# The mLSTM stage of a four-block kernel in another order: rounding beside the taps, roots and normals, and the output chunks head by head

## The chip, the cores and the metric

One core of a Trainium2 chip runs the whole program in one launch. The metric is the device time of one execution in microseconds (us); lower is better. Engines: PE (TensorE, matrix products), DVE (VectorE), ACT (ScalarE), POOL (GpSimd) and SP (SyncE, which here only issues DMAs).

## The reference, cut to what matters

Four blocks follow each other on x (256 tokens, 1024 channels, fp32): an attention mixer with MLP, a second one with MLP, the mLSTM mixer, and a sparse-attention mixer. The change lies wholly in the mLSTM mixer. Cut down:

```python
x_in, z = split(rmsnorm(x) @ w_in, 2)           # 1024 -> 2 x 2048
conv = sum(x_pad[:, tap:tap + S] * conv_w[tap] for tap in range(4))
x_conv = silu(conv + conv_b)
q, k = headwise(x_conv, w_q), headwise(x_conv, w_k)   # blocks of 4 channels
v = headwise(x_in, w_v)
i_pre, f_pre = split(concat(q, k, v) @ w_if + b_if, 2)
hh = mlstm(q, k, v, i_pre, log_sigmoid(f_pre))  # 4 heads of 512
hn = (hh - mean) * rsqrt(var + eps) * ln_w      # per token and head
x = x + ((hn + skip * x_conv) * silu(z)) @ w_out      # 2048 -> 1024
```

## The kernel before, in words

All weights come as 137 chunks of 1 MB, `[128, 2048]` fp32, through a ring of four slots. Each chunk takes four steps in four queues. SP loads it into `raw` (`load_chunk`, line 148; it waits until the chunk four before has been subtracted). ACT rounds it to the short form `w_hi` (`round_chunk`, L158; it waits until PE has used the chunk four before). DVE subtracts, `w_lo = raw - w_hi` (`rest_chunk`, L162; it waits for ACT's round). PE multiplies three times for each product (L192 to L194: high by high, low by high, high by low). `round_for(act, c)` and `rest_for(dve, c)` deal with chunk c + 3, so the number in a call is three below that of the chunk. Each engine runs its instructions strictly in the order in which the code issues them, by hand, and semaphores join the queues. So an instruction that waits holds up all that stand behind it on its engine.

The mLSTM stage (class `Mlstm`) takes 16 input chunks, `c0` on, and 8 output chunks, `o0 = c0 + 16` on. An input chunk gives 256 channels as two tiles of 128 channels by 256 tokens. Chunks 0 to 7 are x, 8 to 15 are z. Lap n over the x chunks does this:

- PE: the chunk's products (`in_whole`, 48 matmuls), then the small block products of chunk n - 2 (`tiles`: keys L1583, values L1591), and in two of the laps the scores of a head (L1606). For chunks 8 and 9 the tiles of chunks 6 and 7 stand in the middle of the chunk.
- DVE: `keep_x(n)` (L1860) takes the result out of its bank, then comes a subtraction `rest_for`, then `taps(n)` (L1875, six operations: taps 1 to 3 of the convolution on two tiles).
- ACT: `tap0(n)` (L1741, tap 0, needs `keep_x(n)`), `silu_c(n - 1)` (L1747, needs `taps(n - 1)`), `keep_tiles(n - 2)` (L1751 and L1755, empties banks 4 to 6 for the next tiles), `round_for(c0 + n)`.
- POOL: `build`, the block-diagonal factors (`ml_bdm`, `ml_bdv`) of the next tiles.

Then come gates, scores and weights; z chunks are taken out by `keep_z` (L1865) on DVE and get their silu on ACT (`silu_z`, L1760). The heads are finished in pairs. DVE takes statistics of the head values (`statistics`, L1932 to L1938), ACT the square root (`root`, L1779), then both normalise (`normals`, L1944 to L1949, and `normal`, L1774). PE turns the result back (`turn_y`, L1660), DVE mixes in the skipped branch (`mix`, L1956), POOL multiplies by silu(z) (L1549), and ACT and DVE split the product into a high and a low part (`high`, L1789, and `keep_low`, L1962). The last eight chunks are the output projection from these parts; DVE adds each half of the 1024 columns to `xres` (`add`, L2042) and ACT takes its squares (`square`, L797) for the next stage's norm.

Of the kernel before, what the change touches and what calls it, by code (L numbers as in the profile page):

```python
# [36 lines left out]
ML_HEADS, ML_INNER = 4, 2 * D  # L37
# [51 lines left out]
def build(nc, x, chunks, small_in, const_in, even_in, ml_in, nsa_in, fnorm_in, out):  # L89
# [55 lines left out]
    chunk_used = sem("chunk_used")  # L145
# [25 lines left out]
    def round_for(act, c):  # L171
        c += AHEAD
        if c < N_CHUNKS:
            round_chunk(act, c, c // RING, c % RING, c < RING)

    def rest_for(dve, c):
        c += AHEAD
        if c < N_CHUNKS:
            rest_chunk(dve, c, c % RING)
# [543 lines left out]
    N_G = D // WIDE  # L723
# [595 lines left out]
    for i in range(8):  # L1319
# [3 lines left out]
        if i < 4:  # L1323
            g = i // 2
# [118 lines left out]
    class Mlstm:  # L1443
# [219 lines left out]
        def pe(self, pe):  # L1663
            c0, inp = self.c0, self.inp
# [53 lines left out]
            pe.wait_ge(self.z_kept.sem, self.z_kept.at(self.N_X))  # L1718
            pe.wait_ge(self.mixed.sem, self.mixed.at(self.after(1, 1)))
            for n in range(N_G * ML_HEADS):  # L1720
                g, hd = divmod(n, ML_HEADS)
                c = self.o0 + n
                pe.wait_ge(lo_ready, c + 1)
                if g == 0:
                    pe.wait_ge(self.y_lo_done.sem, self.y_lo_done.at(self.after(hd, 1)))
                for t in range(TT):
                    last = wide_half(pe, c, t, bank[2 * g + t][:, :], self.y_hi, self.y_lo,
                                     range(hd * ML_HEAD_TILES, (hd + 1) * ML_HEAD_TILES), hd == 0, hd == ML_HEADS - 1)
                    if (n, t) == (0, 0):
                        self.turn_y(pe, 2, 1)  # L1730
                        self.turn_y(pe, 3, 1)
                    if hd == ML_HEADS - 1 and t == 0:
                        last.then_inc(self.t0_done.sem, 1)
                last.then_inc(chunk_used, 1)
# [56 lines left out]
        def act(self, act):  # L1791
            c0, o0, f = self.c0, self.o0, self.forget
            self.inp.act(act, 1)
            self.before.stats.square(act, 1, self.before.added)
            self.stats.factor_act(act)
            round_for(act, c0)
            act.wait_ge(self.rows_done.sem, self.rows_done.at(1))
            act.activation(self.rows[:, :], bank[4][:, 0:S], ACT.Copy).then_inc(self.rows_kept.sem, 1)
            for n in range(self.N_X):
                self.tap0(act, n)  # L1800
                if n >= 1:
                    self.silu_c(act, n - 1)
                if n >= 2:
                    self.keep_tiles(act, n - 2)
                if n >= 1:
                    round_for(act, c0 + n)
            self.silu_c(act, 7)
            self.keep_tiles(act, 6)
            round_for(act, c0 + 8)
            self.silu_z(act, 0)  # L1810
            self.keep_tiles(act, 7)
            round_for(act, c0 + 9)
            f.act(act)
            round_for(act, c0 + 10)
            for hd in range(ML_HEADS):
                self.exp(act, hd)
            act.wait_ge(self.em_in.sem, self.em_in.at(1))
            act.activation(self.em[:, :, :], self.em[:, :, :], ACT.Exp, scale=2.0).then_inc(self.em_ready.sem, 1)
            round_for(act, c0 + 11)
            self.keep(act, 0)  # L1820
            self.keep(act, 1)
            self.skip(act, 0)
            round_for(act, c0 + 12)
            self.keep(act, 2)
            self.keep(act, 3)
            for n in range(1, 5):
                self.silu_z(act, n)
            round_for(act, c0 + 13)
            self.skip(act, 1)
            self.root(act, 0)  # L1830
            self.normal(act, 0)
            self.normal(act, 1)
            self.silu_z(act, 5)
            round_for(act, c0 + 14)
            self.skip(act, 2)
            self.high(act, 0, 0)
            self.high(act, 1, 0)
            self.skip(act, 3)
            self.silu_z(act, 6)
            round_for(act, c0 + 15)  # L1840
            self.root(act, 1)
            self.normal(act, 2)
            self.normal(act, 3)
            self.high(act, 0, 1)
            self.high(act, 1, 1)
            self.silu_z(act, 7)
            for hd, part in self.TURNS[4:]:
                self.high(act, hd, part)
            for n in range(N_G * ML_HEADS):
                round_for(act, o0 + n)  # L1850
                if n == ML_HEADS:
                    self.out_stats.square(act, 0, self.added)
            self.out_stats.square(act, 1, self.added)

# [108 lines left out]
        def dve(self, dve):  # L1965
# [9 lines left out]
            dve.wait_ge(self.rows_kept.sem, self.rows_kept.at(1))  # L1975
            for n in range(self.N_X):
                self.keep_x(dve, n)
                if n >= 2:
                    rest_for(dve, c0 + n - 1)
                self.taps(dve, n)  # L1980
            rest_for(dve, c0 + 7)
            dve.wait_ge(self.wc_ready.sem, self.wc_ready.at(1))
            self.keep_z(dve, 0)
            rest_for(dve, c0 + 8)
# [18 lines left out]
            self.keep_z(dve, 4)  # L2003
            rest_for(dve, c0 + 12)
            self.statistics(dve, 0)
            self.statistics(dve, 1)
            rest_for(dve, c0 + 13)
            self.normals(dve, 0)
            self.keep_z(dve, 5)
            self.mix(dve, 0, 0)  # L2010
            self.statistics(dve, 2)
            self.mix(dve, 1, 0)
# [4 lines left out]
            self.statistics(dve, 3)  # L2017
            self.mix(dve, 0, 1)
            self.mix(dve, 1, 1)
            self.normals(dve, 1)  # L2020
            self.keep_low(dve, 0, 1)
            self.keep_low(dve, 1, 1)
            rest_for(dve, c0 + 15)
            self.keep_z(dve, 7)
            for hd, part in self.TURNS[4:]:
# [2 lines left out]
                self.keep_low(dve, hd, part)  # L2028
            for n in range(N_G * ML_HEADS):
                rest_for(dve, o0 + n)  # L2030
                if n == ML_HEADS:
                    self.add(dve, 0)
            self.add(dve, 1)

        def add(self, dve, g):
            for t in range(TT):
                if t == 0:
                    dve.wait_ge(self.t0_done.sem, self.t0_done.at(g + 1))
                else:
                    dve.wait_ge(chunk_used, self.o0 + (g + 1) * ML_HEADS)  # L2040
                res = xres[:, t, g * WIDE:(g + 1) * WIDE]
                dve.tensor_tensor(res, bank[2 * g + t][:, :], res, ALU.add).then_inc(self.added.sem, 1)  # L2042

# [611 lines left out]
    for b in range(2):  # L2655
        for g in range(GROUPS):
            n = b * GROUPS + g
# [306 lines left out]
def wide_chunks(w, places=None):  # L2964


    k, n = w.shape
    rows = WIDE_KT * P
    if places is None:
        places = [(s, r) for s in range(0, n, WIDE) for r in range(0, k, rows)]  # L2970
    return [w[r:r + rows, s:s + WIDE].reshape(WIDE_KT, P, WIDE).transpose(1, 0, 2).reshape(P, CHUNK)
            for s, r in places]


def lay_out(a):
# [12 lines left out]
    chunks += wide_chunks(a["w_out_odd"][0], [(0, 0), (half, 0), (0, half), (half, half)])  # L2988
    chunks += column_chunks(a["w_up"][1]) + wide_chunks(a["w_down"][1])
    chunks += column_chunks(a["ml_w_in_2"][0])  # L2990
    chunks += wide_chunks(a["ml_w_out_2"][0], [(g * half, hd * half) for g in range(2) for hd in range(ML_HEADS)])
    wn = a["nsa_w_in_2"][0]

    starts = [0, 256, 512, 768] + [1536, 2048, 1024, 1280, 1792, 2304] + [2560 + CW * n for n in range(4)]
# [63 lines left out]
```

## Time and profile before

| what | value |
|---|---|
| time, median of 3 (lowest to highest) | 1066.98 us (1065.24 to 1067.98) |
| profiled execution: its own time, its span | 1066.98 us, 1065.1 us |
| PE busy | 1009.4 us, 95% |
| PE weight load busy | 848.8 us, 80% |
| DVE busy | 645.3 us, 61% |
| ACT busy | 550.3 us, 52% |
| POOL busy | 123.1 us, 12% |
| mean granted clock of PE over the span | 0.985 |
| DMA | 150.38 MB, mean 141 GB/s |

Busy time overlaps between the engines. A weight load overlaps matmuls, and consecutive instructions of one engine overlap a little, so the step from the start of one to the start of the next is somewhat less than its duration. Times in the trace count from the start of the span. The granted clock is a share of full speed; 1.00 is 2.4 GHz and 0.50 is 1.2 GHz. The mLSTM stage lies between about 620 and 808 us, and its output projection begins at 759.

### The profile page before, as it was taken

The numbers are of one execution on the slowest core, as the hardware profiler recorded it, in microseconds if no ns is written. First come the engines' busy times: TensorE is split into PE (matmuls) and PEld (weight loads), VectorE is DVE, ScalarE is ACT, GpSimd is POOL, SyncE is SP. The second block draws the span as 40 slices with busy tenths as digits, with TensorE's granted clock in tenths as the row PEclk, the third lists the DMA queues.
The fourth block names the chain that finished last, engine by engine and source line by source line (L and its number), as shares of the span: only waits on it lengthen the run. The fifth ranks groups of instructions, "written<-read, shape, count | busy, mean of one in ns | idle before, by whom it ended". The sixth has DMA issues, their size and how long they took to land. (4 is left out here: it accounts for less than half of the span.)

```text
span 1065.1 us, 15094 instructions
## 1 busy us (share of the span) xinstructions
PE 1009.4 (95%) x5936; PEld 848.8 (80%) x5936; DVE 645.3 (61%) x1142; ACT 550.3 (52%) x928; POOL 123.1 (12%) x160
## 2 busy tenths in 40 slices
PE   5998999999999999999999999999898999969995
PEld 4865788888887776888888899998687999956675
DVE  4866687754456565677744557757755455367751
ACT  5586555543445776554533355658644245226651
POOL 0565000000000000000000705501301000300000
PEclk9999999999999999999999999999899999989998
DMA  8622455555535342455555533433263444000001
GB/s 338 241 79 80 159 198 198 183 193 181 194 122 200 114 158 70 139 207 181 195 198 188 204 117 119 147 131 119 80 232 141 175 151 150 2 1 2 1 1 60
DMA packets 21927, 150.38 MB, mean 141 GB/s; under 512 B 2528, under 2 KB 2656, under 8 KB 4448
## 3 DMA queue, kind: packets, MB, share of 16 engines
q1 hardware_dynamic: 21856, 149.41, 39.5%
q8 instruction: 47, 0.77, 0.3%
q14 instruction: 24, 0.20, 0.1%
HBM read 148.35 MB, written 1.05 MB: 140 GB/s over the span
## 5 line engine op out<-in xcount | busy, mean ns | idle before, releaser
L162 DVE TENSOR_TENSOR w_lo<-raw,w_hi 128x2048 fp32r<-128x2048 f32 x130 | 299.1, 2303 | 172.7 <-ACT w_hi L158 172.4
L158 ACT ACTIVATE w_hi<-raw 128x2048 fp32r<-128x2048 f32 x136 | 259.8, 1913 | 164.5 <-PE bank L194 164.4
L1166 PE MATMUL bank<-h,w_hi 128*128 128x512 f32 x512 | 181.1, 399 | 0.0
L1167 PE MATMUL bank<-h,w_lo 128*128 128x256 f32 x512 | 143.8, 281 | 0.0
L1166 PEld LDWEIGHTS bank<-h,w_hi 128*128 128x128 f32 x512 | 96.2, 188 | 24.1
L192 PE MATMUL bank<-w_hi,mlp_u_hi 128*128 128x512 f32 x256 | 101.4, 396 | 0.0
L193 PE MATMUL bank<-w_lo,mlp_u_hi 128*128 128x512 f32 x256 | 101.2, 396 | 0.0
L194 PE MATMUL bank<-w_hi,mlp_u_lo 128*128 128x512 f32 x256 | 101.2, 395 | 0.0
L1167 PEld LDWEIGHTS bank<-h,w_lo 128*128 128x128 f32 x512 | 96.7, 189 | 0.0
L192 PE MATMUL bank<-w_hi,h 128*128 128x512 f32 (+1 forms) x176 | 69.4, 394 | 6.8 <-DVE w_lo L2396 5.3
L192 PE MATMUL bank<-h,w_hi 128*128 128x256 f32 x256 | 74.8, 292 | 0.0
L193 PE MATMUL bank<-h,w_hi 128*128 128x256 f32 x256 | 72.4, 283 | 0.0
L194 PE MATMUL bank<-h,w_lo 128*128 128x256 f32 x256 | 72.4, 283 | 0.0
L193 PE MATMUL bank<-w_lo,h 128*128 128x512 f32 (+1 forms) x176 | 67.5, 384 | 0.0
L194 PE MATMUL bank<-w_hi,h 128*128 128x512 f32 (+1 forms) x176 | 67.5, 383 | 0.0
L1213 ACT ACTIVATE mlp_work<-bank 128x256 f32<-128x256 f32 x64 | 21.1, 381 | 77.9 <-PE bank L1167 77.9
L194 PEld LDWEIGHTS bank<-w_hi,mlp_u_lo 128*128 128x128 f32 x256 | 48.1, 188 | 11.6
L192 PEld LDWEIGHTS bank<-w_hi,mlp_u_hi 128*128 128x128 f32 x256 | 48.1, 188 | 11.5
L193 PEld LDWEIGHTS bank<-w_lo,mlp_u_hi 128*128 128x128 f32 x256 | 48.1, 188 | 11.4
L192 PE MATMUL bank<-h_hi_s,w_hi 128*128 128x256 f32 x192 | 55.1, 287 | 0.0
L193 PE MATMUL bank<-h_lo_s,w_hi 128*128 128x256 f32 x192 | 54.3, 283 | 0.0
L194 PE MATMUL bank<-h_hi_s,w_lo 128*128 128x256 f32 x192 | 54.3, 283 | 0.0
(400 smaller groups left out, 2061.1 us busy)
## 6 DMA issues: line engine op xcount, KB each, us to landing
raw<-in_chunks SPq DMA_DIRECT2D x136, 1024.0 KB, 4.8
xres<-in_x SPq DMA_DIRECT2D x2, 512.0 KB, 6.1
raw<-in_chunks SPq DMA_DIRECT2D x2, 512.0 KB, 8.3
out<-final_xn SPq DMA_DIRECT2D x2, 512.0 KB, 2.7
ml_z<-in_ml SPq DMA_DIRECT2D x1, 896.0 KB, 6.2
small<-in_small SPq DMA_DIRECT2D x1, 583.0 KB, 14.1
even_const<-in_even SPq DMA_DIRECT2D x1, 576.0 KB, 15.7
final_gain<-in_fnorm SPq DMA_DIRECT2D x1, 512.0 KB, 4.3
```

The source lines that it names most:

```text
L158: act.activation(w_hi[slot][:, :], raw[slot][:, :], ACT.Copy).then_inc(hi_ready, 1)
L162: dve.tensor_tensor(w_lo[slot][:, :], raw[slot][:, :], w_hi[slot][:, :].bitcast(F32), ALU.subtract).then_inc(lo_ready, 1)
L192: pe.matmul(dst, a_hi, b_hi, start=start, stop=False)
L193: pe.matmul(dst, a_hi, b_lo, start=False, stop=False)
L194: return pe.matmul(dst, a_lo, b_hi, start=False, stop=stop)
L1166: pe.matmul(dst[:, :], w_hi[slot][:, cols], h[:, k, :, :], start=(k == 0), stop=False)
L1167: last = pe.matmul(dst[:, 0:S], w_lo[slot][:, cols], h[:, k, 0, :], start=False, stop=(k == KT - 1))
L1213: act.activation(self.low[half], self.up_bank(n, half)[:, S:2 * S], ACT.Copy).then_inc(self.low_ready.sem, 1)
```

## The change

It keeps all computation and all sizes, and moves instructions in four places:

1. In the loop over the x chunks ACT does `silu_c(n - 1)` ahead of `tap0(n)`, and DVE's subtraction in lap n is for chunk c0 + n + 3 and no longer for c0 + n + 2; the extra one behind the loop goes.
2. In the middle, ACT's rounds for c0 + 12 and c0 + 13 stand at other places, and with them a `silu_z` and a `skip`; on DVE the subtraction for c0 + 13 comes between the two `statistics`, and `keep_z(5)` ahead of `normals(0)`.
3. At the second pair of heads, ACT does four `high` ahead of `root(1)` and the normals, and DVE the `keep_low` that go with them ahead of `normals(1)`.
4. The output projection goes head by head with the two column groups inside, and no longer group by group; the weights are laid out in that order. Both groups' squares come at the end, and the first group's `add` behind the last subtraction.

```diff
--- before.py
+++ after.py
@@ -1718,7 +1718,7 @@
             pe.wait_ge(self.z_kept.sem, self.z_kept.at(self.N_X))
             pe.wait_ge(self.mixed.sem, self.mixed.at(self.after(1, 1)))
             for n in range(N_G * ML_HEADS):
-                g, hd = divmod(n, ML_HEADS)
+                hd, g = divmod(n, N_G)
                 c = self.o0 + n
                 pe.wait_ge(lo_ready, c + 1)
                 if g == 0:
@@ -1797,9 +1797,9 @@
             act.wait_ge(self.rows_done.sem, self.rows_done.at(1))
             act.activation(self.rows[:, :], bank[4][:, 0:S], ACT.Copy).then_inc(self.rows_kept.sem, 1)
             for n in range(self.N_X):
-                self.tap0(act, n)
                 if n >= 1:
                     self.silu_c(act, n - 1)
+                self.tap0(act, n)
                 if n >= 2:
                     self.keep_tiles(act, n - 2)
                 if n >= 1:
@@ -1820,13 +1820,14 @@
             self.keep(act, 0)
             self.keep(act, 1)
             self.skip(act, 0)
-            round_for(act, c0 + 12)
             self.keep(act, 2)
             self.keep(act, 3)
-            for n in range(1, 5):
+            for n in range(1, 4):
                 self.silu_z(act, n)
+            round_for(act, c0 + 12)
+            self.silu_z(act, 4)
+            self.skip(act, 1)
             round_for(act, c0 + 13)
-            self.skip(act, 1)
             self.root(act, 0)
             self.normal(act, 0)
             self.normal(act, 1)
@@ -1838,19 +1839,18 @@
             self.skip(act, 3)
             self.silu_z(act, 6)
             round_for(act, c0 + 15)
+            self.high(act, 0, 1)
+            self.high(act, 1, 1)
             self.root(act, 1)
             self.normal(act, 2)
             self.normal(act, 3)
-            self.high(act, 0, 1)
-            self.high(act, 1, 1)
             self.silu_z(act, 7)
             for hd, part in self.TURNS[4:]:
                 self.high(act, hd, part)
             for n in range(N_G * ML_HEADS):
                 round_for(act, o0 + n)
-                if n == ML_HEADS:
-                    self.out_stats.square(act, 0, self.added)
-            self.out_stats.square(act, 1, self.added)
+            for g in range(N_G):
+                self.out_stats.square(act, g, self.added)
 
 
 
@@ -1975,10 +1975,9 @@
             dve.wait_ge(self.rows_kept.sem, self.rows_kept.at(1))
             for n in range(self.N_X):
                 self.keep_x(dve, n)
-                if n >= 2:
-                    rest_for(dve, c0 + n - 1)
+                if n >= 1:
+                    rest_for(dve, c0 + n)
                 self.taps(dve, n)
-            rest_for(dve, c0 + 7)
             dve.wait_ge(self.wc_ready.sem, self.wc_ready.at(1))
             self.keep_z(dve, 0)
             rest_for(dve, c0 + 8)
@@ -2003,10 +2002,10 @@
             self.keep_z(dve, 4)
             rest_for(dve, c0 + 12)
             self.statistics(dve, 0)
+            rest_for(dve, c0 + 13)
             self.statistics(dve, 1)
-            rest_for(dve, c0 + 13)
+            self.keep_z(dve, 5)
             self.normals(dve, 0)
-            self.keep_z(dve, 5)
             self.mix(dve, 0, 0)
             self.statistics(dve, 2)
             self.mix(dve, 1, 0)
@@ -2017,9 +2016,9 @@
             self.statistics(dve, 3)
             self.mix(dve, 0, 1)
             self.mix(dve, 1, 1)
-            self.normals(dve, 1)
             self.keep_low(dve, 0, 1)
             self.keep_low(dve, 1, 1)
+            self.normals(dve, 1)
             rest_for(dve, c0 + 15)
             self.keep_z(dve, 7)
             for hd, part in self.TURNS[4:]:
@@ -2028,7 +2027,7 @@
                 self.keep_low(dve, hd, part)
             for n in range(N_G * ML_HEADS):
                 rest_for(dve, o0 + n)
-                if n == ML_HEADS:
+                if n == N_G * ML_HEADS - 1:
                     self.add(dve, 0)
             self.add(dve, 1)
 
@@ -2037,7 +2036,7 @@
                 if t == 0:
                     dve.wait_ge(self.t0_done.sem, self.t0_done.at(g + 1))
                 else:
-                    dve.wait_ge(chunk_used, self.o0 + (g + 1) * ML_HEADS)
+                    dve.wait_ge(chunk_used, self.o0 + N_G * (ML_HEADS - 1) + g + 1)
                 res = xres[:, t, g * WIDE:(g + 1) * WIDE]
                 dve.tensor_tensor(res, bank[2 * g + t][:, :], res, ALU.add).then_inc(self.added.sem, 1)
 
@@ -2988,7 +2987,7 @@
     chunks += wide_chunks(a["w_out_odd"][0], [(0, 0), (half, 0), (0, half), (half, half)])
     chunks += column_chunks(a["w_up"][1]) + wide_chunks(a["w_down"][1])
     chunks += column_chunks(a["ml_w_in_2"][0])
-    chunks += wide_chunks(a["ml_w_out_2"][0], [(g * half, hd * half) for g in range(2) for hd in range(ML_HEADS)])
+    chunks += wide_chunks(a["ml_w_out_2"][0], [(g * half, hd * half) for hd in range(ML_HEADS) for g in range(2)])
     wn = a["nsa_w_in_2"][0]
 
     starts = [0, 256, 512, 768] + [1536, 2048, 1024, 1280, 1792, 2304] + [2560 + CW * n for n in range(4)]
```

VectorE, laps 1 and 2 of the loop over the x chunks: `ml_x<-bank` is `keep_x`, `w_lo` the subtraction, `ml_c` the taps. Before:

```order
L1860 TENSOR_TENSOR ml_x<-bank,ml_rows 128x2x256
L1875 SCALAR_TENSOR_TENSOR ml_c<-ml_x,small,ml_c 128x255 x2
L1875 SCALAR_TENSOR_TENSOR ml_c<-ml_x,small,ml_c 128x254 x2
L1875 SCALAR_TENSOR_TENSOR ml_c<-ml_x,small,ml_c 128x253 x2
L1860 TENSOR_TENSOR ml_x<-bank,ml_rows 128x2x256
L162 TENSOR_TENSOR w_lo<-raw,w_hi 128x2048
```

The place in the difference, lap 1:

```order
 L1875 SCALAR_TENSOR_TENSOR ml_c<-ml_x,small,ml_c 128x253 x2
 L1860 TENSOR_TENSOR ml_x<-bank,ml_rows 128x2x256
+L162 TENSOR_TENSOR w_lo<-raw,w_hi 128x2048
 L1875 SCALAR_TENSOR_TENSOR ml_c<-ml_x,small,ml_c 128x255 x2
 L1875 SCALAR_TENSOR_TENSOR ml_c<-ml_x,small,ml_c 128x254 x2
```

There is now a subtraction in lap 1, which had none; in the later laps it stands where it stood, but takes the next chunk.

ScalarE, end of the first pair of heads: `ml_k<-bank` are the copies of turned weights, `ml_c` is `skip`, `ml_z` is `silu_z`, `w_hi` the round.

```order
 L1770 ACTIVATE ml_k<-bank 128x384 x2
 L1784 ACTIVATE ml_c<-ml_c,small 128x256 x4
-L158 ACTIVATE w_hi<-raw 128x2048
 L1770 ACTIVATE ml_k<-bank 128x384 x2
 L1760 ACT_TABLE_LOAD
-L1760 ACTIVATE ml_z<-ml_z 128x512 x4
-L158 ACTIVATE w_hi<-raw 128x2048
+L1760 ACTIVATE ml_z<-ml_z 128x512 x3
+L158 ACTIVATE w_hi<-raw 128x2048
+L1760 ACTIVATE ml_z<-ml_z 128x512
 L1784 ACTIVATE ml_c<-ml_c,small 128x256 x4
+L158 ACTIVATE w_hi<-raw 128x2048
```

The first round moved behind two copies, a table load and three silus, the second behind the four `skip`.

ScalarE, second pair of heads: `ml_y_hi` is `high`, `ml_std` the root, `ml_x<-bank` the normals.

```order
 L1760 ACTIVATE ml_z<-ml_z 128x512
 L158 ACTIVATE w_hi<-raw 128x2048
+L1789 ACTIVATE ml_y_hi<-ml_z 128x256 x4
 L1779 ACT_TABLE_LOAD
 L1779 ACTIVATE ml_std<-ml_var 128x4
 L1774 ACTIVATE ml_x<-bank,ml_nm,ml_rs 128x4x128 x2
-L1789 ACTIVATE ml_y_hi<-ml_z 128x256 x4
```

The four `high` moved from behind the normals to ahead of the root's table load.

## Rows read from the trace of the kernel before

**Rows 1.** The page, section 1: busy us, share of the span, instructions.
```profile
PE 1009.4 (95%) x5936; PEld 848.8 (80%) x5936; DVE 645.3 (61%) x1142; ACT 550.3 (52%) x928; POOL 123.1 (12%) x160
```

**Rows 2.** Waits of PE, 625 to 770: line, releaser, total us, times, longest.
```profile
PE bank L192 <- DVE ml_z L1865: 3.8, 1, 3.8
PE bank L1583 <- ACT ml_c L1747: 0.7, 1, 0.7
```

**Rows 3.** Windows: stretch, its length, busy us of each engine, clock, DMA share, GB/s.
```profile
638.00:690.00 52.00, 51.88 (x401) 50.48 (x400) 36.82 (x48) 32.20 (x55) 28.03 (x40) 1.00 0.36 122
...
759.00:770.00 11.00, 10.93 (x43) 8.86 (x44) 6.94 (x16) 5.04 (x10) 6.02 (x8) 0.79 0.28 98
```

**Rows 4.** Timeline of DVE in the loop: start, duration, instruction, idle before and releaser.
```profile
633.63 0.68 DVE L1860 TENSOR_TENSOR ml_x<-bank,ml_rows 128x512 f32<-128x512 f32 x1
634.89 2.46 DVE L1875 SCALAR_TENSOR_TENSOR ml_c<-ml_x,small,ml_c 128x255 f32<-128x255 f32 x6 [0.58 <-ACT ml_c L1741]
...
670.69 0.69 DVE L1860 TENSOR_TENSOR ml_x<-bank,ml_rows 128x512 f32<-128x512 f32 x1 [1.68 <-PE bank L194]
671.30 2.28 DVE L162 TENSOR_TENSOR w_lo<-raw,w_hi 128x2048 fp32r<-128x2048 f32 x1
673.50 3.04 DVE L1875 SCALAR_TENSOR_TENSOR ml_c<-ml_x,small,ml_c 128x255 f32<-128x255 f32 x6
```

**Rows 5.** Timeline of ACT, lap 6 of the loop.
```profile
671.42 0.91 ACT L1741 ACTIVATE ml_c<-ml_x,small 128x256 f32<-128x256 f32 x2 [2.98 <-DVE ml_x L1860]
672.24 0.89 ACT L1747 ACTIVATE ml_c<-ml_c,small 128x256 f32<-128x256 f32 x2
673.03 0.57 ACT L1751 ACTIVATE ml_k<-bank 128x512 f32<-128x512 f32 x1
...
674.07 1.91 ACT L158 ACTIVATE w_hi<-raw 128x2048 fp32r<-128x2048 f32 x1
```

**Rows 6.** Timeline of PE: tiles of chunk 6, first turn of head 0, output projection.
```profile
685.67 1.10 PE L1583 MATMUL bank<-ml_c,ml_bdm 128*128 128x256 f32 x4
...
738.18 0.60 PE L1660 MATMUL bank<-const,ml_x 128*128 128x128 f32 x4
...
759.07 0.80 PE L192 MATMUL bank<-w_hi,ml_y_hi 128*128 128x512 f32 x1 [3.85 <-DVE ml_z L1865]
```

**Rows 7.** Timeline of ACT, both pairs of heads.
```profile
726.87 0.87 ACT L1770 ACTIVATE ml_k<-bank 128x384 f32<-128x384 f32 x2 [1.84 <-PE bank L1630]
...
729.06 2.19 ACT L1760 ACTIVATE ml_z<-ml_z 128x512 f32<-128x512 f32 x4
731.16 1.89 ACT L158 ACTIVATE w_hi<-raw 128x2048 fp32r<-128x2048 f32 x1
732.96 1.69 ACT L1784 ACTIVATE ml_c<-ml_c,small 128x256 f32<-128x256 f32 x4
...
751.02 1.28 ACT L1779 ACT_TABLE_LOAD   x1
752.32 0.21 ACT L1779 ACTIVATE ml_std<-ml_var 128x4 f32<-128x4 f32 x1
```

**Rows 8.** Timeline of DVE, both pairs of heads.
```profile
727.27 1.29 DVE L1932 BATCH_NORM_STATS2 ml_bn<-bank 128x6 f32<-128x512 f32 x2
...
728.88 0.16 DVE L1938 SCALAR_TENSOR_TENSOR ml_var<-ml_d,ml_mv 128x2 f32<-128x2 f32 x1
...
752.88 1.52 DVE L1949 TENSOR_SCALAR ml_x<-bank,ml_mv,ml_rs 128x512 f32<-128x512 f32 x2
...
758.33 0.68 DVE L1865 TENSOR_TENSOR ml_z<-bank,ml_rows 128x512 f32<-128x512 f32 x1
```

**Rows 9.** Timeline of POOL, the products of heads 0 and 1, second half.
```profile
750.80 2.83 POOL L1549 TENSOR_TENSOR ml_z<-ml_c,ml_z 128x256 f32<-128x256 f32 x4 [6.02 <-DVE ml_c L1956]
```

**Rows 10.** Timeline of DVE, end of the output projection.
```profile
805.50 0.68 DVE L2042 TENSOR_TENSOR xres<-bank,xres 128x512 f32<-128x512 f32 x1
806.86 0.69 DVE L2042 TENSOR_TENSOR xres<-bank,xres 128x512 f32<-128x512 f32 x1 [0.68 <-PE bank L194]
```

## The prediction

> **What bounds the kernel now.** I read the page first: TensorE (PE) is busy for 95% of the span, the other engines far less [rows 1]. So an edit counts only where it makes PE wait or spares it a wait. The waits of PE over the mLSTM stage then show one large one, 3.8 us, ahead of the output projection, ended by VectorE's (DVE) `keep_z` [rows 2]. The windows show what follows it: over the 11 us from 759 the granted clock averages 0.79, while from 638 to 690, the loop over the first eight chunks, PE is busy for 51.88 of 52 us at full clock [rows 3]. A mean of 0.79 over 11 us is 0.21 x 11 / 0.5 = 4.6 us at the lower level (1.2 GHz); work is half as fast there, so that wait costs 2.3 us beyond itself. Last I laid the timelines of PE, DVE and ScalarE (ACT) beside the new order. PE's own order changes only in the output projection; the question is whether the other engines still deliver in time.
>
> **The loop over the x chunks (the largest term).** In lap n DVE does `keep_x(n)`, a subtraction (`rest_for`) and `taps(n)`. Before, that subtraction was for the chunk that ACT rounded in the lap before. Now it is for the chunk that ACT rounds at the end of the same lap, and that round stands behind `tap0(n)`, which waits for `keep_x(n)`, and behind `keep_tiles(n-2)`. One lap becomes a closed chain, and `taps(n)` and `keep_x(n+1)` are queued behind the waiting subtraction. Its links: from `keep_x` to `tap0` 0.73 (670.69 to 671.42), `tap0` 0.82 (to 672.24, where the next one starts), copies out of the banks 1.04 (673.03 to 674.07), round 1.91 and 0.03 to its reader [rows 4, 5], subtraction 2.20 (671.30 to 673.50), taps 2.97 (3.04 less the overlap) [rows 4]. The sum is 9.7 us. `silu_c`, now ahead of `tap0`, runs beside `keep_x` and costs at most 0.1 a lap.
>
> PE's own lap is shorter: between `keep_x(1)` at 633.63 and `keep_x(6)` at 670.69 [rows 4] lie 37.1 us for five laps, 7.4 us each, the scores of two heads included, and PE was busy all through. The new chain loses 2.3 us a lap against it. Part of that is swallowed by PE's lead: it needs lap n only for its tiles, two chunks on. I follow the new chain from `keep_x(1)` at 633.63. The first lap has no copies and the shorter taps: 0.73 + 0.82 + 1.91 + 0.03 + 2.20 + 2.37 (2.46 less overlap, the row at 634.89) = 8.1, which I put at 8.4 for busier neighbours; `keep_x(2)` at 642.0. Five laps on, `keep_x(7)` starts at 642.0 + 5 x 9.7 = 690.5. PE feels it at the small products on tiles 12 and 13 in the middle of chunk 8: they need bank 4 emptied by `keep_tiles(5)`, which is 0.73 + 0.82 + 0.57 = 2.1 us behind `keep_x(7)` [rows 5], so at 692.6. Before, they began at 685.67 [rows 6]. The loop costs 692.6 - 685.67 = 7.0 us, in one long wait there and shorter ones at the tiles of chunks 2 and 4. Bounds: with the short taps in all laps the period is 9.1 and the cost 3.6; with `silu_c` in the way, 8.
>
> What could change the taps is the third engine. They take 2.46 us in the lap at 634.89 and 3.04 at 673.50 [rows 4]. By the Trainium skill ("GPSIMD Engine Reference", section "Key points") GpSimd shares its interfaces to SBUF with VectorE and contends with it where an instruction has two SBUF inputs, as the taps and the subtraction both have. If by that rule the builds of the next tiles, which start when PE ends its tiles, came to lie outside the taps, the loop would cost the 3.6 of the lower bound; I expect them to overlap still and keep 7.0.
>
> After the loop PE sets the pace again. `rest_for(c0 + 7)` is gone from behind the loop and `keep_z(0)` comes right behind `taps(7)`, at 700.2; nothing of PE waits for either until chunk 10. The later steps move by the 7.0.
>
> **The middle: chunks 12 to 14 (times of before, without the shift).** ACT's round for c0 + 12 moves behind two copies, a table load and three `silu_z`. The copies start at 726.87, since PE turns these heads only then, and end at 727.74; the load, 1.28, ends at 729.06; three of the four silus are 1.6, so 730.7; the round, 1.85, ends at 732.5 [rows 7]. DVE's subtraction waits for it, where before DVE was past it and into its statistics at 727.27 [rows 8]. Now: subtraction 732.6 to 734.8; `statistics(0)` 1.77 (727.27 to 728.88 + 0.16) to 736.6; on ACT meanwhile `silu_z(4)` 0.5, `skip(1)` 1.7 and the next round 1.9, to 736.5 [rows 7]; second subtraction to 738.8; `statistics(1)` to 740.6; `keep_z(5)`, 0.6, beside the root, to 741.2; first normals from 741.5 (0.3 for the two tiny operations that lie within the 0.56 from a root to its normals, below), the one that PE needs done at 742.3. PE reaches `turn_y(0, 0)` at 738.18 [rows 6]: it will wait 4.2 us. ACT's own chain moves by about 5, so I take 4.5 for the chain behind.
>
> **The second root.** Before it followed the round: table load at 751.02, root at 752.32 [rows 7]. Now four `high` stand ahead, and they follow GpSimd's four products, which end at 750.80 + 2.83 = 753.6 [rows 9]. The last `high` ends about 0.5 later at 754.1, with the load the root is at 755.4, 3.1 later than before. Normals start 0.56 behind the root (752.32 to 752.88) and take 1.5 [rows 7, 8], the subtraction 2.2: `keep_z(7)` starts at 759.7 instead of 758.33 [rows 8], 1.4 later, since the `keep_low` that stood between are done already. The chain to the start of the output projection grows by 4.5 + 1.4 = 5.9. Bounds: 4.2 if everything but PE's wait is caught up, 7 with ACT's larger shift.
>
> The trace has the sqrt 1.30 us behind the start of its load [rows 7]. The Trainium skill ("ScalarE: Activation LUTs", section "What ACT_TABLE_LOAD costs") puts about 1.38 us of drain on top of such a load. By that rule the root moved behind the `high` would come still later; as the load ends 0.02 before the sqrt starts, I give the drain nothing. With it the time would be about 1.4 higher, at 1085.4.
>
> **The output projection.** The chunks now go head by head. The low parts of heads 2 and 3 are needed two chunks later, but PE did not wait there, so it gains nothing. The first group's add moves to the end: behind the last subtraction at 805.50 stand two adds more, 0.64 each. The last add was held by PE until 806.86 [rows 10]; it now starts at 805.50 + 3 x 0.64 = 807.4: 0.5 later, on the path to the next norm (0 if the last subtraction is earlier, 1 if the squares on ACT queue too). The DMAs move the same bytes; a load for a slot follows its subtraction, still a chunk or more ahead of its round, at nothing.
>
> **The clock.** After the wait of 3.8 us it cost 2.3 (above). The new wait in the loop is as long: 2.0, as PE sets the pace behind it. The one at 738 slows PE's three values products and through them DVE: 1.5. The wait ahead of the output projection was paid before: 0. Together 3.5; bounds 0 and 7.
>
> **Sum**: 7.0 + 5.9 + 0.5 + 3.5 = 16.9 us on the profiled execution's 1066.98 (span 1065.1 and 1.9 around it), which is the median shown too: 1083.9, rounded to 1083.5. Bounds: 3.6 + 4.2 + 0 + 0 = 7.8 and 8 + 7 + 1 + 7 = 23.
>
> **Rivals.** (a) PE's lead swallows the loop. `keep_x(7)` need only start by 685.67 - 2.1 = 683.6 for it to cost nothing, a lap of 8.3 us. Then only the middle counts: 5.9 + 0.5 + 1.5 = 7.9, 1075. For it: the short taps alone bring the lap to 9.1. Against: every other link is a duration that the trace has, and 1.4 a lap more would have to overlap. (b) The waits in the loop, coming every other chunk, keep PE at 1.2 GHz over much of 650 to 700. Half the speed over some 30 us is 15 us of work lost, part of it inside the waits: some 13 more, 1097. For it: the clock did fall after 3.8 us. Against: a wait of 0.7 [rows 2] left 638 to 690 at full clock, and a lower clock in the loop eats PE's waits first, as these end with DVE's chain. (c) The other side: `keep_z(5)` and the second round earlier bring DVE to `keep_z(7)` before PE ends chunk 15. Then the 3.8 us wait and its 2.3 of clock go: 1060.9. It is so if DVE has `keep_z(7)` started by 754.5, 3.8 sooner. Against: the root that DVE needs is moved later. (d) The edits lie beside PE's work after all, within 0.3%, 1067: only if the subtraction finds its round done, which the lap's order excludes.
>
> **Chances.** Forecast 0.70 (0.10 of it for short taps in all laps, 3.4 less, 1080), (a) 0.12, (b) 0.11, (c) 0.04, (d) 0.03. Range 1074 to 1091, which holds (a) nearly whole. About 0.3% (3 us) is what a measurement of this kernel can tell from no change: faster 0.04, same 0.03, slower 0.93.
>
> **What would show it.** DVE's `w_lo` waiting for ACT's `w_hi` in each lap from 1 to 7, and `keep_x` starts 9.7 apart where now they are 7.5 and 10.2 in turn; a wait of PE of some 5 us in the middle of chunk 8 for ACT's `ml_k` copy; one of some 4 us at `turn_y(0, 0)` for DVE or ACT; the output projection beginning some 16 us later. It is wrong if `keep_x` starts stay where they are, or if PE's largest wait is still the one for `keep_z(7)` and smaller than 3.8.

## The result, and the profile after

| | before | changed |
|---|---|---|
| median | 1066.11 us (1063.79 to 1067.98, 4 runs) | 1083.39 us (1080.83 to 1084.57, 4 runs) |
| profiled execution, its span | 1066.98 us, 1065.1 us | 1081.82 us, 1080.0 us |
| PE busy | 1009.4 us (95%) | 1014.0 us (94%) |

The changed kernel takes 1.016 times as long, 95% interval 1.0131 to 1.019; that is 17 us, 14 to 20. The forecast was 1083.5. All times compare undisturbed executions: one of run 1, 1139.63 us at a granted clock of 0.84, is left out.

First the waits of PE (TensorE) from 620 to 830 of the changed kernel: line, releaser, total us, times, longest.

```profile
PE bank L1660 <- ACT ml_x L1774: 7.4, 2, 4.0
PE bank L1583 <- ACT ml_k L1751: 7.4, 4, 4.1
PE bank L274 <- DVE ninn_diag L260: 4.5, 1, 4.5
PE bank L192 <- DVE ml_z L1865: 1.4, 1, 1.4
```

Before there were 3.8 and 0.7 in this stage [rows 2]. Now there are 7.4 for the copies that empty bank 4, in the loop, 7.4 for the normals, and 1.4 is left of the old wait. The 4.5 stands at the end of the stage, ahead of the next norm; before it was 4.0.

DVE in the loop, the lines that answer to [rows 4] (start, duration, instruction, idle before and what ended it):

```profile
628.74 0.68 DVE L1860 TENSOR_TENSOR ml_x<-bank,ml_rows 128x512 f32<-128x512 f32 x1
632.38 0.69 DVE L1860 TENSOR_TENSOR ml_x<-bank,ml_rows 128x512 f32<-128x512 f32 x1
635.84 2.29 DVE L162 TENSOR_TENSOR w_lo<-raw,w_hi 128x2048 fp32r<-128x2048 f32 x1 [2.78 <-ACT w_hi L158]
638.05 3.05 DVE L1875 SCALAR_TENSOR_TENSOR ml_c<-ml_x,small,ml_c 128x255 f32<-128x255 f32 x6
641.03 0.68 DVE L1860 TENSOR_TENSOR ml_x<-bank,ml_rows 128x512 f32<-128x512 f32 x1
...
679.51 0.68 DVE L1860 TENSOR_TENSOR ml_x<-bank,ml_rows 128x512 f32<-128x512 f32 x1
684.02 2.29 DVE L162 TENSOR_TENSOR w_lo<-raw,w_hi 128x2048 fp32r<-128x2048 f32 x1 [3.83 <-ACT w_hi L158]
686.23 3.04 DVE L1875 SCALAR_TENSOR_TENSOR ml_c<-ml_x,small,ml_c 128x255 f32<-128x255 f32 x6
689.20 0.68 DVE L1860 TENSOR_TENSOR ml_x<-bank,ml_rows 128x512 f32<-128x512 f32 x1
```

The subtraction waits for `w_hi` 2.78 us in lap 1 and 3.8 in each later lap, and no `keep_x` waits for PE any more. `keep_x(2)` at 641.03 and `keep_x(7)` at 689.20 are 48.2 us apart, 9.63 a lap.

PE at the places of [rows 6]:

```profile
652.88 1.10 PE L1583 MATMUL bank<-ml_c,ml_bdm 128*128 128x256 f32 x4 [1.83 <-ACT ml_k L1751]
672.16 1.10 PE L1583 MATMUL bank<-ml_c,ml_bdm 128*128 128x256 f32 x4 [1.25 <-ACT ml_k L1751]
691.44 1.48 PE L1583 MATMUL bank<-ml_c,ml_bdm 128*128 128x256 f32 x4 [4.14 <-ACT ml_k L1751]
...
749.74 0.80 PE L1660 MATMUL bank<-const,ml_x 128*128 128x128 f32 x4 [3.96 <-ACT ml_x L1774]
770.60 1.94 PE L1660 MATMUL bank<-const,ml_x 128*128 128x128 f32 x8 [3.46 <-ACT ml_x L1774]
773.94 0.79 PE L192 MATMUL bank<-w_hi,ml_y_hi 128*128 128x512 f32 x1 [1.40 <-DVE ml_z L1865]
```

The traces do not start the stage at the same time. `keep_x(0)` is at 629.98 before and at 628.74 here: 1.24 us that this execution was ahead before any changed instruction. From here on I take each shift against `keep_x(0)` of the same trace, so 1.24 is added to a time of this one. The tiles in chunk 8 begin 7.0 us later than before (691.44 + 1.24 against 685.67), `turn_y(0, 0)` 12.8 (749.74 + 1.24 against 738.18), the output projection 16.1 (773.94 + 1.24 against 759.07), and `diag`, the first step of the next stage's norm on DVE (L260, 825.17 here, 810.31 before), 16.1 too. From there to the end of the span it is 254.8 us in both. So the whole difference of the two traces lies in the mLSTM stage.

DVE falls behind most in the first of the closed laps. Before, `keep_x(2)` and `keep_x(7)` were at:

```profile
637.26 0.68 DVE L1860 TENSOR_TENSOR ml_x<-bank,ml_rows 128x512 f32<-128x512 f32 x1
...
680.93 0.69 DVE L1860 TENSOR_TENSOR ml_x<-bank,ml_rows 128x512 f32<-128x512 f32 x1 [4.39 <-PE bank L194]
```

Against these `keep_x(2)` is 5.0 us late and `keep_x(7)` 9.5. Lap 1 had no subtraction before and took 3.63; the changed one takes 8.65. The five laps behind it add 4.5 together. PE is held up by 7.0 of the 9.5, as the rest was slack.

### The profile page after: what moved, and what is told of

Its sections match the earlier page's. It is cut to its first block and busy times, and to the rows that moved or that the text cites. A ratio compares the mean times of both kernels' runs of the same rounds, so it can differ in the third digit from the quotient of the medians.

```text
span 1080.0 us, 15094 instructions
## 1 busy us (share of the span) xinstructions
PE 1014.0 (94%) x5936; PEld 852.8 (79%) x5936; DVE 646.5 (60%) x1142; ACT 551.4 (51%) x928; POOL 125.7 (12%) x160
```

## The experiments

Shifts are the traces', from `keep_x(0)` or from the tiles in chunk 8 where these are untouched, up to `diag` where nothing else is said. Times with an interval are the ratios times the 1065 us of before. The plain differences of the medians lie up to 2.5 us away from them, inside the intervals: +9.1 and +9.4 for the loop, +9.4, +2.4 and +0.1 for runs 2 to 4, +8.5, +15.1 and +25.3 for runs 5 to 7, -1.7 for each of runs 8 and 9.

**1. The loop alone**, measured twice. The trace is from the second time.

```diff
             for n in range(self.N_X):           # ACT
-                self.tap0(act, n)
                 if n >= 1:
                     self.silu_c(act, n - 1)
+                self.tap0(act, n)
...
                 self.keep_x(dve, n)              # DVE
-                if n >= 2:
-                    rest_for(dve, c0 + n - 1)
+                if n >= 1:
+                    rest_for(dve, c0 + n)
                 self.taps(dve, n)
-            rest_for(dve, c0 + 7)
```

> The kernel before with the edits of the loop over the x chunks alone. Theory (closed lap): the subtraction waits about 3.8 us for ACT's round in each lap, keep_x starts lie 9.6 to 9.7 us apart, PE waits some 4 us for the ml_k copy in the middle of chunk 8 and is at the lower clock behind it; +8.7 us over before (7.0 of chain and 1.7 of clock). The wait of 3.8 us ahead of the output projection stays. Rival (PE's lead swallows it, and the 17 us of the whole come mainly from what follows): under +3 us. Rival (the three parts only cost together, as each makes the other late): +4 us or less.

> The kernel before with the edits of the loop alone once more, for its trace and a second time. Theory (closed lap): a wait of 4.1 us in the middle of chunk 8 with the clock at the lower level behind it, everything behind the loop 8.7 us later than before, and the wait of 3.8 us ahead of the output projection unchanged: +8.5 us over before. Rival (part of it comes back behind the loop): +6.5 us or less, with a shorter wait ahead of the output projection.

Measured: +6.6 us (3.6 to 9.5; ratio 1.0062, 1.0034 to 1.0089) and +7.8 us (5.1 to 10.4; ratio 1.0073, 1.0048 to 1.0098). In the second's trace, PE:

```profile
653.62 1.53 PE L1583 MATMUL bank<-ml_c,ml_bdm 128*128 128x256 f32 x4 [1.83 <-ACT ml_k L1751]
692.23 2.04 PE L1583 MATMUL bank<-ml_c,ml_bdm 128*128 128x256 f32 x4 [4.02 <-ACT ml_k L1751]
...
746.15 0.60 PE L1660 MATMUL bank<-const,ml_x 128*128 128x128 f32 x4
...
767.03 0.80 PE L192 MATMUL bank<-w_hi,ml_y_hi 128*128 128x512 f32 x1 [3.85 <-DVE ml_z L1865]
```

Here `keep_x(0)` is at 629.48. `turn_y(0, 0)` and the output projection are both 8.5 us later than before, and the old wait of 3.85 is untouched. So this is the chain's 7.0 and 1.5 for the clock, and nothing comes back ahead of the output projection, which rules out the rival of +6.5 with a shorter wait there. By `diag` it is 7.9; 0.6 comes back inside the projection, whose start ran less at the lower clock. The theory of the closed lap holds. The rival under 3 us is out by both intervals, the one of 4 us or less by the second.

**2. The middle alone.**

```diff
-            round_for(act, c0 + 12)             # ACT
             self.keep(act, 2)
             self.keep(act, 3)
-            for n in range(1, 5):
+            for n in range(1, 4):
                 self.silu_z(act, n)
-            round_for(act, c0 + 13)
+            round_for(act, c0 + 12)
+            self.silu_z(act, 4)
             self.skip(act, 1)
+            round_for(act, c0 + 13)
...
+            rest_for(dve, c0 + 13)              # DVE
             self.statistics(dve, 1)
-            rest_for(dve, c0 + 13)
+            self.keep_z(dve, 5)
             self.normals(dve, 0)
-            self.keep_z(dve, 5)
```

> The kernel before with the edits of the middle alone (rounds for c0 + 12 and c0 + 13 moved on ACT, the subtraction and keep_z(5) on DVE). Theory: PE waits 4 us at turn_y(0, 0), the values products behind it run at the lower clock, and keep_z(7) comes 4.5 to 6 us later: +5.5 us. Rival (the new wait takes the place of the old one of 3.8 us ahead of the output projection, as DVE catches up): +0.5 us, and the old wait is gone.

Measured: +7.3 us (4.4 to 10.4; ratio 1.0069, 1.0041 to 1.0098). PE:

```profile
683.00 1.10 PE L1583 MATMUL bank<-ml_c,ml_bdm 128*128 128x256 f32 x4
...
739.65 1.09 PE L1660 MATMUL bank<-const,ml_x 128*128 128x128 f32 x4 [3.96 <-ACT ml_x L1774]
...
763.39 0.80 PE L192 MATMUL bank<-w_hi,ml_y_hi 128*128 128x512 f32 x1 [3.85 <-DVE ml_z L1866]
```

This trace is 2.67 ahead at the tiles (683.00 against 685.67). `turn_y(0, 0)` comes 4.1 us later and the projection 7.0, 7.6 by `diag`. The new wait does not take the place of the old one: both are there in full, 3.96 and 3.85, since the chain that releases the old one runs over the same normals. The rival, in which the new wait takes the old one's place, is out. The theory's mechanism holds, and its 5.5 was 1.5 to 2 too small: the 7.0 is the 4.1 of `turn_y(0, 0)` and 2.9 of lower clock right behind it, as the stretch from `turn_y(0, 0)` to the next transposes takes 5.87 us here and 3.02 before.

**3. The second root alone.**

```diff
+            self.high(act, 0, 1)                # ACT
+            self.high(act, 1, 1)
             self.root(act, 1)
             self.normal(act, 2)
             self.normal(act, 3)
-            self.high(act, 0, 1)
-            self.high(act, 1, 1)
...
-            self.normals(dve, 1)                # DVE
             self.keep_low(dve, 0, 1)
             self.keep_low(dve, 1, 1)
+            self.normals(dve, 1)
```

> The kernel before with the second root and its normals behind the four high and keep_low, alone. Theory: root 3.1 us later, keep_z(7) 1.4 us later, so +1.4 us, PE's wait of 3.8 us split into one for the normals and one for keep_z. Rival (table switch with a drain of 1.38 us on top): +2.8 us. Rival (all of the 3.1 us reaches PE): +3.1 us.

Measured: +0.1 us (-2.8 to 3.0; ratio 1.0001, 0.9974 to 1.0028), which by itself decides nothing. The trace does:

```profile
684.41 1.10 PE L1583 MATMUL bank<-ml_c,ml_bdm 128*128 128x256 f32 x4
...
756.08 1.94 PE L1660 MATMUL bank<-const,ml_x 128*128 128x128 f32 x8 [3.46 <-ACT ml_x L1774]
759.42 0.79 PE L192 MATMUL bank<-w_hi,ml_y_hi 128*128 128x512 f32 x1 [1.40 <-DVE ml_z L1865]
```

The one wait became two, 3.46 and 1.40, and the projection starts 1.6 us later (759.42 + 1.26 against 759.07), 1.0 by `diag`. The rivals of 2.8 and 3.1 us do not fit the trace.

**4. The output projection alone.**

```diff
-                g, hd = divmod(n, ML_HEADS)
+                hd, g = divmod(n, N_G)
...
-                if n == ML_HEADS:
+                if n == N_G * ML_HEADS - 1:
                     self.add(dve, 0)
```

with the weights laid out head by head and both groups' squares at the end, as in the change.

> The kernel before with the output projection head by head alone, adds and squares of both groups at the end. Theory: +0.5 us (two adds of 0.64 us in front of the last one, 1.28 less the 0.7 that it waited for PE). Rival (the low parts were late for PE after all): 1 us or more faster. Rival (four squares queue on ACT): +1.2 us.

Measured: -1.4 us (-4.3 to 1.6; ratio 0.9987, 0.996 to 1.0015). In the trace the four adds stand in a row:

```profile
804.67 2.48 DVE L2041 TENSOR_TENSOR xres<-bank,xres 128x512 f32<-128x512 f32 x4
```

The projection starts with the same wait of 3.85, PE's wait ahead of the next norm is 4.5 instead of 4.0, and `diag` is 0.5 us later (809.95 + 0.89 against 810.31). The rival of 1 us or more faster finds nothing in the trace, and that of 1.2 is too large there; the times alone exclude neither.

**5. The changed kernel, taps ahead of the subtraction.**

```diff
                 self.keep_x(dve, n)
+                self.taps(dve, n)
                 if n >= 1:
                     rest_for(dve, c0 + n)
-                self.taps(dve, n)
```

> The changed kernel with one swap: in each lap DVE does the taps ahead of the subtraction, so that only the next keep_x stands behind the wait for ACT's round. Theory (the cost of the loop is the taps queued behind that wait): the lap from keep_x through the round (4.5) and the subtraction (2.2) is 6.8 us, shorter than PE's 7.4, so keep_x starts follow PE again, the loop costs nothing and the whole is 9 us faster than the changed kernel, +7.5 us over before. Rival (any wait of DVE for the same lap's round costs): at most 2 us faster than the changed kernel, about +15 us over before.

Measured: +7.6 us over before (4.8 to 10.4; ratio 1.0071, 1.0045 to 1.0098), where the changed kernel is 17 us over. DVE in laps 5 and 6, and the `keep_x` of lap 7:

```profile
660.34 0.69 DVE L1860 TENSOR_TENSOR ml_x<-bank,ml_rows 128x512 f32<-128x512 f32 x1 [2.42 <-PE bank L194]
661.61 2.90 DVE L1875 SCALAR_TENSOR_TENSOR ml_c<-ml_x,small,ml_c 128x255 f32<-128x255 f32 x6 [0.58 <-ACT ml_c L1741]
664.87 2.29 DVE L162 TENSOR_TENSOR w_lo<-raw,w_hi 128x2048 fp32r<-128x2048 f32 x1 [0.36 <-ACT w_hi L158]
667.88 0.69 DVE L1860 TENSOR_TENSOR ml_x<-bank,ml_rows 128x512 f32<-128x512 f32 x1 [0.72 <-PE bank L194]
...
678.12 0.69 DVE L1860 TENSOR_TENSOR ml_x<-bank,ml_rows 128x512 f32<-128x512 f32 x1 [3.42 <-PE bank L194]
```

DVE still takes the same lap's round, but waits 0.36 us for it and not 3.83, as the taps fill the time, and `keep_x` waits for PE again in these laps. By `diag` this kernel is 9.7 us ahead of the changed one (+6.4 against +16.1). The rival's +15 is out. The cost of the loop was the queue behind the wait, and not that the subtraction is for this lap's chunk, nor that lap 1 has one more: both are so here too.

**6. The changed kernel, the first round of the middle back at its place.**

```diff
+            round_for(act, c0 + 12)
             self.keep(act, 2)
             self.keep(act, 3)
-            for n in range(1, 4):
+            for n in range(1, 5):
                 self.silu_z(act, n)
-            round_for(act, c0 + 12)
-            self.silu_z(act, 4)
```

> The changed kernel with ACT's round for c0 + 12 (and silu_z(4)) back at its place ahead of the two copies; the round for c0 + 13 stays behind the skip and DVE's subtraction for it between the statistics. Theory (each of the two rounds adds its own wait): DVE's first wait of 7.9 us goes, the second subtraction still waits for its round until 3 us before the normals, and PE's wait at turn_y(0, 0) falls from 4.0 to about 2.3 us: 2 us faster than the changed kernel, +15 us over before. Rival (the round for c0 + 12 is all of the middle): the wait at turn_y(0, 0) is gone and the kernel is 6 us faster than the changed one, +11 us over before.

Measured: +14.2 us over before (10.2 to 18.1; ratio 1.0133, 1.0096 to 1.017). DVE:

```profile
731.89 2.29 DVE L162 TENSOR_TENSOR w_lo<-raw,w_hi 128x2048 fp32r<-128x2048 f32 x1 [0.40 <-ACT w_hi L158]
...
741.51 2.29 DVE L162 TENSOR_TENSOR w_lo<-raw,w_hi 128x2048 fp32r<-128x2048 f32 x1 [5.64 <-ACT w_hi L158]
```

In the changed kernel the first of the two is:

```profile
739.99 2.29 DVE L162 TENSOR_TENSOR w_lo<-raw,w_hi 128x2048 fp32r<-128x2048 f32 x1 [7.90 <-ACT w_hi L158]
```

This wait is gone (0.40 instead of 7.90), but the second subtraction, between the statistics, now waits 5.64 for its own round, which ACT does behind table load, silus and skip. PE's wait at `turn_y(0, 0)` falls from 3.96 to 2.15 only. In the trace this kernel is 2.0 us ahead of the changed one at the projection, 0.2 of it from before the middle; the times alone cannot tell it from 6 us. So the second moved round alone makes the normals late by over half of the wait, and the first adds 1.8. The first round moved alone was not tested.

**7. The changed kernel, silu_c behind tap0 as before.**

```diff
+                self.tap0(act, n)
                 if n >= 1:
                     self.silu_c(act, n - 1)
-                self.tap0(act, n)
```

> The changed kernel with ACT's silu_c behind tap0 again, as before, but DVE's subtraction still for the same lap's round. Theory (closed lap): 0.8 us of silu_c comes into the chain, keep_x starts lie 10.5 us apart instead of 9.65, and the kernel is 4.5 us slower than the changed one, +21.5 us over before. Rival (silu_c hides beside something else, its place does not matter): within 1 us of the changed kernel.

Measured: +24.0 us over before (19.5 to 28.3; ratio 1.0225, 1.0183 to 1.0266). The direction is the theory's and the rival is out, but the trace has 7.7 us over the changed kernel, not 4.5. From `keep_x(2)` to `keep_x(7)` a lap is 10.4 us, close to the 10.5 expected. Lap 1 is 10.9 instead of 8.65 (`keep_x` at 631.59 and 642.53). ACT in it:

```profile
632.31 0.91 ACT L1741 ACTIVATE ml_c<-ml_x,small 128x256 f32<-128x256 f32 x2 [2.73 <-DVE ml_x L1860]
633.24 1.28 ACT L1747 ACT_TABLE_LOAD   x1
634.53 0.91 ACT L1747 ACTIVATE ml_c<-ml_c,small 128x256 f32<-128x256 f32 x2
```

I had forgotten silu's table load. With `silu_c` behind `tap0(1)` it stands inside the chain and costs 1.3; in the changed kernel it lies in ACT's idle time. The laps together are 6.1 of the 7.7. The rest is clock: over the 20 us from 690 it is 0.79 and then 0.87 behind a wait of 5.5 us, where the changed kernel has 0.83 and 1.00. So the first half of part 1 is a gain in itself: it spares 0.8 us a lap where the lap is closed, and a table load at its start.

**8 and 9. Looking for a better kernel.** Run 8 is the kernel before with `keep_z(7)` ahead of four `keep_low` and a subtraction:

```diff
             self.normals(dve, 1)
+            self.keep_z(dve, 7)
             self.keep_low(dve, 0, 1)
             self.keep_low(dve, 1, 1)
             rest_for(dve, c0 + 15)
-            self.keep_z(dve, 7)
```

> The kernel before with keep_z(7) directly behind normals(1), ahead of four keep_low and the last subtraction on DVE. Theory (PE's wait of 3.8 us ahead of the output projection is the queue in front of keep_z(7)): PE begins when the low parts of head 0 are ready, at 756 instead of 759, 3 us earlier and with up to 2 us less at the lower clock: 3 to 5 us faster than before. Rival (the wait passes to the low parts or to the rounded chunk that now comes later): no gain, within 1 us of before.

Measured: -2.1 us (-4.8 to 0.5; ratio 0.998, 0.9955 to 1.0005), not clear of no change, nor of the rival's 1 us. In the trace the projection starts 3.3 us earlier and `diag` is 4.2 us earlier, with waits of 0.60, 0.64 and 0.15 us where 3.85 was.

Run 9 adds the loop of run 5 (`silu_c` first, taps ahead of this lap's subtraction) to it.

> The kernel before with the two things that the runs so far favour: silu_c ahead of tap0 on ACT with DVE's taps ahead of the subtraction for the same lap's round, and keep_z(7) directly behind normals(1). Theory (each spares PE a wait of its own): 1.3 us from the loop, where the 0.7 us wait at the first tiles goes, and 4.2 us at the output projection, as in the two runs' traces: 5 us faster than before. Rival (the later subtractions of the loop or the later chunk of the projection come due once PE is earlier): 2 us or less.

Measured: -3.5 us (-5.6 to -1.4; ratio 0.9967, 0.9947 to 0.9987), 1062.93 us median against 1064.61: faster than both kernels, though by the times neither told from run 8 (1062.44) nor from the rival's 2 us. Waits of PE from 600 to 830:

```profile
PE bank L274 <- DVE ninn_diag L260: 4.0, 1, 4.0
PE bank L1660 <- DVE ml_c L1956: 0.8, 2, 0.6
PE bank L192 <- DVE ml_y_lo L1962: 0.6, 1, 0.6
```

By `diag` it is 5.5 us earlier than before, the 1.3 and 4.2 of the theory. The span shows less, 1061.4 against 1065.1, although this execution was also 1.5 ahead at `keep_x(0)`: behind `diag` it took 258.1 us, where before took 254.8. The granted clock there was lower than in run 8, whose code behind `diag` is the same and which took 254.2. First run 9, then run 8, both from 925 to 950 (window, its length, then busy time of PE, PEld, DVE, ACT and POOL, and the clock):

```profile
925.00:950.00 25.00, 17.53 (x70) 13.64 (x70) 16.66 (x38) 2.95 (x5) 0.72 (x1) 0.73 0.00 0
```

```profile
925.00:950.00 25.00, 16.71 (x83) 12.53 (x82) 17.19 (x41) 4.72 (x10) 0.72 (x1) 0.86 0.00 1
```

PE was busy longer with 13 fewer products. What made the clock fall more often in this execution was not tested.

## Why the prediction was right or wrong, point by point

- **The loop's chain, 7.0.** The delay held. Lap 9.63 against 9.70, `keep_x(7)` at 690.4 on the clock of before (689.20 + 1.24) against 690.5, the tiles at 692.7 against 692.6, all links as read. The first lap was 8.65, not 8.4. In the changed kernel `silu_c` cost nothing, as said; run 5 showed that the queue behind the wait is the cause.
- **PE's lap of 7.4, and 2.3 us lost a lap.** This reading was wrong, though the forecast did not use it. The 7.4 averages a short opening lap of 3.63 and one of 8.11 with the later ones of 7.5 and 10.2 in turn, and these make 8.9 a lap. Against these the chain loses 0.7 a lap, and over half of DVE's delay comes from lap 1. The sum came out because it followed the new chain in absolute times and compared its end with before.
- **The upper bound of 8 for the loop, with `silu_c` in the way.** Too low: in run 7, where it is in the way, the laps are another 6.1 us longer.
- **Where PE waits in the loop.** Held: 1.83 and 1.25 at the tiles of chunks 2 and 4, 4.14 in the middle of chunk 8 (5 forecast).
- **The clock behind the loop, 2.0.** 1.7 here (the stretch before `turn_y` is 8.7 later, less the 7.0) and 1.5 in run 1. The windows of the changed kernel from 690 have the granted clock at 0.83:

```profile
690.00:700.00 10.00, 8.56 (x50) 8.19 (x51) 5.86 (x8) 5.18 (x10) 4.70 (x6) 0.83 0.33 121
```

- **The wait at `turn_y(0, 0)`, 4.2.** It was 4.1 later in the whole and in run 2 alike.
- **Middle and second root, 5.9, and 1.5 of clock.** 7.45 in the whole (16.1 less 8.66), right in sum. It is 4.1 of wait and 1.6 of second root (run 3), against 5.9 forecast, and 1.7 of clock: `turn_y(0, 0)` to the next transposes took 4.73 us (749.74 to 754.47), 3.02 before. In run 2 the same clock term was 2.9, which is why the parts by themselves, 7.0 and 1.6, add up to more than the whole. A clock term differs by about 1 us from one execution to the next.
- **The output projection, 0.5, and no clock.** The half microsecond of adds is in run 4's trace. That the clock there would cost as before was missed: in the changed kernel the eight transposes between the two waits (1.94 us, 1.30 before) and part of the second wait lay in it, and fewer of the projection's products. That gave 0.5 back. Hence no net cost between the projection's start and `diag`.
- **The sum, 16.9.** The two traces differ by 16.1 in the stage, and by 14.9 in span, as the changed one was 1.2 ahead before it; the medians differ by 17.3. That the median met 1083.5 to a tenth is luck: the interval is 6 us wide, the sum gave 1083.9 before it was rounded, and it stood on a before of 1066.98, where the four executions have a median of 1066.11.
- **Rivals.** (a), PE's lead, was already in the calculation and swallowed no more: run 1. (b), a long stretch at 1.2 GHz, did not come: from 650 to 700 the granted clock was 0.97 on average in the changed kernel. (c) and (d) are out by the result.
- **The second root's table load.** In the changed kernel it takes 1.30 us from the load's start to the sqrt, as the price taken from the rows had it:

```profile
767.73 1.28 ACT L1779 ACT_TABLE_LOAD   x1
769.03 0.20 ACT L1779 ACTIVATE ml_std<-ml_var 128x4 f32<-128x4 f32 x1
```

  The Trainium skill ("ScalarE: Activation LUTs", section "What ACT_TABLE_LOAD costs") adds a drain of 1.38 us to a load. By that rule the sqrt would start 2.66 us behind the load's start; it starts 1.30 behind it, and the load itself starts as the last `high` ends; the measurement decides.
- **The builds beside the taps.** They overlapped still, as expected, and the lower bound of 3.6 us for the loop did not come true. The taps took 2.46 us where POOL was idle (lap 0 of both kernels), 3.05 and 3.04 with five of POOL's operations under them (the rows at 638.05 and 686.23) and 2.74 with two:

```profile
657.57 2.74 DVE L1875 SCALAR_TENSOR_TENSOR ml_c<-ml_x,small,ml_c 128x255 f32<-128x255 f32 x6
```

  Where more of the build fell under the subtraction, this took 2.50 instead of 2.29 (last section), so the lap was 9.6 there and 9.7 elsewhere.

## What to carry to other kernels

In queues that run in order, look at what stands behind a wait before you look at the wait: with six operations queued behind it the same subtraction for the same round made the kernel 9.7 us slower, in the traces, than with them in front. Where two engines hand work to each other twice in one lap, add up the links around the lap and compare the sum with the bound engine's lap in the steady laps, without those at the start; the excess is paid every lap once the lead is used up. And a wait already on the path does not absorb a new one if both hang on the same chain.

## What the runs showed of the hardware

A product of GpSimd lasted as long as VectorE's subtraction beside it. POOL in lap 3 of the changed kernel, beside DVE's subtraction from 655.14 to 657.64:

```profile
654.59 0.40 POOL L1526 TENSOR_TENSOR ml_bdm<-ml_blk_m,const 128x128 f32<-128x128 f32 x1 [5.34 <-PE bank L1591]
...
655.45 2.45 POOL L1526 TENSOR_TENSOR ml_bdm<-ml_blk_m,const 128x128 f32<-128x128 f32 x1
```

The same product took 0.40 us ahead of the subtraction and 2.45 under it, ending 0.26 behind it. GpSimd had slack here. The Trainium skill ("GPSIMD Engine Reference", section "Key points") has GpSimd contend with a VectorE instruction that reads two SBUF inputs; by that rule, the trace agrees: 2.45 us against 0.40.

The clock did not answer equal waits equally. Behind a wait of 1.83 us at the same instruction the four products took 1.10 us in the changed kernel and 1.53 in run 1's trace, where the granted clock from 650 to 660 was 0.83 and not 1.00. That cost run 1 nothing by chunk 8, since PE's next wait of 1.25 went in its place. Behind waits of about 4 us the cost was 1.5 and 1.7 after the loop and 1.7 and 2.9 at `turn_y(0, 0)`. By these runs a term of this kind is an estimate of 1.5 to 3 us a wait, and no finer one.
